# Another placement of the stages between the expert steps in a decoder trunk

### What is the reference?

```python
def peer(x, w_query, sub_keys, u_emb, v_emb):
    ...
        s1, i1 = lax.top_k(sc[:, :, 0], K)
        s2, i2 = lax.top_k(sc[:, :, 1], K)
        ...
        top_s, pos = lax.top_k(cand, K)
        eidx = jnp.take_along_axis(cidx, pos, axis=-1)
        g = jax.nn.softmax(top_s, axis=-1)
        u = u_emb[eidx]
        hval = jax.nn.gelu(jnp.einsum('thkd,td->thk', u, xb, preferred_element_type=jnp.float32), approximate=False)
        w = (g * hval).astype(xb.dtype)
        return jnp.einsum('thk,thkd->td', w, v_emb[eidx])
...
for i in range(DEPTH):
    mix = diff_attention(...) if i % N_MIXERS == 0 else swa_attention(...)
    x = layer_norm(DN_ALPHA * x + mix, ln1_g[i], ln1_b[i])
    x = layer_norm(DN_ALPHA * x + peer(x, pk_w_query[i], pk_sub_keys[i], pk_u[i], pk_v[i]), ln2_g[i], ln2_b[i])
```

### What was edited?

Only the table `BETWEEN` differs. For each engine the same stages are named in the same order, but about 250 of the entries have a step number one to five higher or lower. The part for the last window block and the last routing (window block 3, block 7), with `-` before and `+` after:

```diff
     "pe": {
-        194: [("turn", 6), ("keys_values", 3)],
-        195: [("queries", 3, 0), ("queries", 3, 1), ("turn_keys", 3)], 197: [("turn_queries", 3)],
-        200: [("window_scores", 3)], 202: [("turn_exps", 3)], 204: [("window_values", 3)], 206: [("turn_output", 3)],
-        207: [("output", 3, 0), ("output", 3, 1)], 210: [("turn", 7)],
-        211: [("route_queries", 3, 0), ("route_queries", 3, 1)], 213: [("turn_route_queries", 3)],
-        214: [("route", 7)],
+        194: [("turn", 6), ("keys_values", 3), ("queries", 3, 0), ("queries", 3, 1), ("turn_keys", 3)],
+        195: [("turn_queries", 3), ("window_scores", 3)], 200: [("turn_exps", 3)], 201: [("window_values", 3)],
+        202: [("turn_output", 3)], 203: [("output", 3, 0)], 205: [("output", 3, 1)], 208: [("turn", 7)],
+        209: [("route_queries", 3, 0)], 210: [("route_queries", 3, 1), ("turn_route_queries", 3)],
+        211: [("route", 7)],
...
     "act": {
-        195: [("keys_twice", 3)], 197: [("copy_queries", 3), ("keys_raw", 3)], 202: [("window", 3)],
-        204: [("copy_exps", 3)], 207: [("copy_output", 3)], 209: [("root", 7)], 211: [("copy_turned", 7)],
-        212: [("repeat_tokens", 7, 0)], 213: [("copy_route_queries", 3)],
-        214: [("route_queries", 3), ("repeat_tokens", 7, 1)], 215: [("route", 7)],
+        198: [("copy_queries", 3), ("keys_raw", 3)], 200: [("window", 3)], 201: [("copy_exps", 3)],
+        203: [("copy_output", 3)], 207: [("root", 7)], 209: [("copy_turned", 7)], 211: [("repeat_tokens", 7, 0)],
+        212: [("copy_route_queries", 3)], 213: [("route_queries", 3)], 214: [("repeat_tokens", 7, 1), ("route", 7)],
...
     "dve": {
-        195: [("route", 6, 9)], 200: [("keys_values", 3), ("queries", 3)], 202: [("window", 3)],
-        207: [("window_values", 3)], 209: [("add_window", 3), ("moments", 7)], 210: [("norm", 7)],
-        216: [("route", 7, 0), ("route", 7, 1)], 217: [("route", 7, 2)], 218: [("route", 7, 3)],
-        221: [("route", 7, 4)], 223: [("route", 7, 5), ("add_sums", 6), ("moments", 8)], 225: [("route", 7, 6)],
+        195: [("choose", 3), ("route", 6, 9)], 200: [("keys_values", 3), ("queries", 3), ("window", 3)],
+        203: [("window_values", 3)], 208: [("add_window", 3), ("moments", 7)], 210: [("norm", 7)],
+        216: [("route", 7, 0), ("route", 7, 1), ("route", 7, 2)], 218: [("route", 7, 3)], 219: [("route", 7, 4)],
+        223: [("route", 7, 5), ("add_sums", 6), ("moments", 8)], 224: [("route", 7, 6)], 225: [("norm", 8)],
```

Two earlier parts of TensorE's table that the prediction speaks of:

```diff
-        12: [("values", 4)],
-        13: [("first_queries", 1, 0), ("first_queries", 1, 1)], 16: [("turn_exps0", 5)],
-        18: [("values", 5), ("turn_first_queries", 1)], 20: [("route", 1)], 21: [("scores", 6)],
+        7: [("mix", 1), ("turn_exps0", 4)], 11: [("turn_first", 1), ("scores", 5), ("values", 4)],
+        12: [("first_queries", 1, 0)], 15: [("first_queries", 1, 1), ("turn_exps0", 5)],
+        16: [("values", 5), ("turn_first_queries", 1)], 17: [("route", 1)], 18: [("scores", 6), ("turn_out", 4)],
...
-        85: [("first_queries", 4, 0), ("first_queries", 4, 1), ("turn_out", 10)], 86: [("turn_out", 11)],
+        82: [("values", 11), ("turn_first", 4), ("first_queries", 4, 0), ("first_queries", 4, 1), ("turn_out", 10), ("turn_out", 11)],
```

More of the change, by code:

```diff
@@ L73 @@
[L73 to L77, removed]
@@ L84 @@
[L84 to L88, removed]
@@ L89 @@
[L89 to L94, removed]
@@ new lines @@
+        22: [("turn_out", 5)], 26: [("scores", 7)], 27: [("turn_exps0", 6), ("mix", 2)], 30: [("values", 6)],
+        36: [("scores", 8)], 37: [("turn_exps0", 7), ("turn_first", 2), ("values", 7)],
+        40: [("first_queries", 2, 0), ("first_queries", 2, 1), ("turn_out", 6)],
+        43: [("turn_first_queries", 2), ("turn_out", 7)], 44: [("route", 2), ("mix", 3)], 46: [("scores", 9)],
+        48: [("turn_exps0", 8)], 50: [("values", 8)], 53: [("scores", 10)], 55: [("turn_first", 3)],
+        58: [("turn_exps0", 9)], 60: [("first_queries", 3, 0)],
@@ new lines @@
+        62: [("first_queries", 3, 1), ("values", 9), ("turn_first_queries", 3)], 64: [("turn_out", 8)],
+        66: [("turn_out", 9)], 67: [("scores", 11)], 69: [("mix", 4)], 70: [("turn_exps0", 10), ("values", 10)],
+        73: [("route", 3)], 76: [("turn_exps0", 11)],
+        82: [("values", 11), ("turn_first", 4), ("first_queries", 4, 0), ("first_queries", 4, 1), ("turn_out", 10), ("turn_out", 11)],
+        84: [("mix", 5)], 89: [("turn", 0)],
+        90: [("keys_values", 0), ("queries", 0, 0), ("queries", 0, 1), ("turn_first", 5)], 92: [("turn_keys", 0)],
@@ new lines @@
+        94: [("turn_queries", 0)],
+        95: [("first_queries", 5, 0), ("first_queries", 5, 1), ("window_scores", 0), ("turn_exps", 0)],
+        97: [("window_values", 0)], 100: [("turn_output", 0)], 101: [("output", 0, 0)], 102: [("output", 0, 1)],
+        104: [("queries", 1, 0)], 105: [("queries", 1, 1)], 107: [("turn", 1), ("route_queries", 0, 0)],
+        110: [("route_queries", 0, 1), ("turn_route_queries", 0), ("route", 4)], 115: [("turn_queries", 1)],
+        131: [("turn", 2)], 132: [("keys_values", 1)], 134: [("window_scores", 1)],
@@ new lines @@
+        136: [("turn_exps", 1), ("window_values", 1)], 138: [("turn_output", 1)], 139: [("output", 1, 0)],
+        140: [("output", 1, 1)], 141: [("turn_keys", 1)], 142: [("turn", 3)], 144: [("route_queries", 1, 0)],
+        145: [("route_queries", 1, 1)], 147: [("turn_route_queries", 1)], 148: [("route", 5)], 160: [("turn", 4)],
+        161: [("keys_values", 2)], 165: [("queries", 2, 0), ("queries", 2, 1)],
+        166: [("turn_keys", 2), ("turn_queries", 2)], 168: [("window_scores", 2)], 169: [("turn_exps", 2)],
@@ new lines @@
+        170: [("window_values", 2)], 171: [("turn_output", 2)], 172: [("output", 2, 0), ("output", 2, 1)],
+        175: [("turn", 5)], 177: [("route_queries", 2, 0), ("route_queries", 2, 1)],
+        178: [("turn_route_queries", 2), ("route", 6)],
+        194: [("turn", 6), ("keys_values", 3), ("queries", 3, 0), ("queries", 3, 1), ("turn_keys", 3)],
+        195: [("turn_queries", 3), ("window_scores", 3)], 200: [("turn_exps", 3)], 201: [("window_values", 3)],
+        202: [("turn_output", 3)], 203: [("output", 3, 0)], 205: [("output", 3, 1)], 208: [("turn", 7)],
@@ L103 @@
+        209: [("route_queries", 3, 0)], 210: [("route_queries", 3, 1), ("turn_route_queries", 3)],
+        211: [("route", 7)],
     },
     "act": {
[L105 to L140, removed]
-        192: [("root", 6), ("route_exp", 6, 1)], 193: [("offer", 3)], 194: [("copy_turned", 6)],
@@ L142 @@
[L142 to L147 removed]
+        2: [("copy_exps0", 3)], 4: [("take", 3), ("head_root", 1)], 5: [("copy_out", 2)],
@@ new lines @@
+        7: [("copy_out", 3), ("exps", 4)], 9: [("root_first", 1)], 11: [("route_exp", 0, 1)],
+        14: [("copy_exps0", 4), ("take", 4), ("copy_first", 1)], 15: [("exps", 5)], 17: [("copy_exps0", 5)],
+        19: [("join_first_queries", 1), ("take", 5), ("copy_first_queries", 1), ("repeat_tokens", 1, 0), ("head_root", 2), ("route", 1), ("repeat_tokens", 1, 1)],
+        21: [("route_exp", 1, 0)], 22: [("copy_out", 4)], 23: [("repeat_tokens", 1, 2), ("copy_out", 5), ("exps", 6)],
+        27: [("repeat_tokens", 1, 3)], 29: [("copy_exps0", 6)], 35: [("take", 6)],
@@ new lines @@
+        36: [("exps", 7), ("root_first", 2)], 37: [("copy_exps0", 7)], 39: [("route_exp", 1, 1)],
+        40: [("copy_first", 2), ("take", 7), ("head_root", 3)],
+        43: [("join_first_queries", 2), ("copy_out", 6), ("copy_out", 7), ("copy_first_queries", 2)],
+        44: [("exps", 8)], 47: [("route", 2)], 49: [("root_first", 3), ("repeat_tokens", 2, 0)],
+        51: [("copy_exps0", 8)], 52: [("route_exp", 2, 0), ("take", 8), ("exps", 9), ("repeat_tokens", 2, 1)],
+        53: [("repeat_tokens", 2, 2)], 56: [("copy_first", 3)], 60: [("copy_exps0", 9)],
@@ new lines @@
+        63: [("join_first_queries", 3), ("repeat_tokens", 2, 3), ("route_exp", 2, 1)],
+        64: [("take", 9), ("copy_first_queries", 3)], 65: [("head_root", 4), ("exps", 10), ("copy_out", 8)],
+        70: [("copy_out", 9)], 71: [("copy_exps0", 10), ("take", 10)], 74: [("exps", 11)], 77: [("root_first", 4)],
+        80: [("copy_exps0", 11), ("route", 3), ("repeat_tokens", 3, 0)],
+        82: [("take", 11), ("repeat_tokens", 3, 1), ("copy_first", 4), ("head_root", 5)], 83: [("route_exp", 3, 0)],
@@ new lines @@
+        112: [("route_queries", 0), ("repeat_tokens", 4, 0)], 113: [("route", 4)], 116: [("repeat_tokens", 4, 1)],
+        122: [("repeat_tokens", 4, 2), ("repeat_tokens", 4, 3), ("fade", 1), ("route_exp", 4, 0)], 131: [("root", 2)],
+        133: [("copy_turned", 2)], 135: [("route_exp", 4, 1)], 136: [("window", 1)], 137: [("copy_exps", 1)],
+        139: [("keys_twice", 1), ("copy_output", 1)], 142: [("keys_raw", 1)], 143: [("root", 3)],
+        145: [("copy_turned", 3), ("repeat_tokens", 5, 0), ("repeat_tokens", 5, 1)], 147: [("copy_route_queries", 1)],
```

(66 more changed lines are left out.)

33 lines of the change are left out of this document (8 added, 25 removed).

### What did one profiled run look like?

How to read it: one execution, slowest core, us unless ns; L and a number is a source line. 1 busy time by engine, 2 the same in 40 slices (tenths; PEclk the granted TensorE clock), 3 DMA queues, 4 the chain that set the end, 5 groups by cost and what they waited for, 6 DMA issues and landing times.

```text
span 991.5 us, 15393 instructions; the slowest of 8 cores (975.4 to 991.5 us)
## 1 busy us (share of the span) xinstructions
PE 567.5 (57%) x5546; PEld 281.3 (28%) x5546; DVE 638.4 (64%) x1742; ACT 448.9 (45%) x1121; POOL 297.7 (30%) x263
## 2 busy tenths in 40 slices
PE   8899984565464466442655544653566367533332
PEld 7788751221221122111422202310232023200000
DVE  3666227857875877545755678477675886696344
ACT  3775335745663654633333533462345345452222
POOL 0000002433343433322133443333433344334330
PEclk9899996775786576657756755685758565755555
DMA  8556537999999999999999899999999989789995
GB/s 221 185 192 198 184 120 245 307 339 344 331 332 340 339 338 320 323 317 340 330 332 322 268 323 340 339 330 339 331 334 333 342 284 317 248 281 334 339 344 188
DMA packets 49772, 295.30 MB, mean 298 GB/s; under 512 B 8216, under 2 KB 9760, under 8 KB 18720
## 3 DMA queue, kind: packets, MB, share of 16 engines
q0 software_dynamic: 36864, 251.68, 75.7%
q1 hardware_dynamic: 12832, 42.63, 13.6%
HBM read 310.54 MB, written 0.52 MB: 314 GB/s over the span
## 4 chain that ended last, share of the span: by engine, by line
DMA 34%; PE 23%; DVE 20%; ACT 12%; issue 8%; another core or an unknown queue 1%; POOL 1%; SPq 0%; POOLq 0%; DVEq 0%; ACTq 0%
DMA ring<-in_pk_uv,ew_eidx 32%; PE accA L837 6%; DVE ring L1540 5%; DVE accB L1540 2%; DMA da_w<-in_da_w 2%; ACT ew_gelu L1244 2%; ACT L1244 2%; PE cb L980 2%; PE cb L716 2%; ACT ew_diag L1248 1%; ACT ew_xrep L1234 1%; PE accA L613 1%; PE cb L676 1%; PE cb L995 1%
## 5 line engine op out<-in xcount | busy, mean ns | idle before, releaser
L575 POOL DMA_INDIRECT ring<-in_pk_uv,ew_eidx x256 | 296.9, 1160 | 669.6 <-PE accA L837 458.3
L837 PE MATMUL accA<-ring,ew_diag 128*32 128x256 f32 x2048 | 237.2, 553 | 347.1 <-ACT ew_diag L1248 339.0
L1540 DVE SCALAR_TENSOR_TENSOR ring<-ring,ew_xrep 128x1024 f32<-128x1024 f32 x192 | 232.5, 1223 | 150.6 <-DMA ring<-in_pk_uv,ew_eidx 149.3
L1244 ACT ACTIVATE ew_gelu<-sel,ew_h 128x32 f32<-128x32 f32 x256 | 81.8, 319 | 335.0 <-DVE ring L1540 243.5
L837 PEld LDWEIGHTS accA<-ring,ew_diag 128*32 128x32 f32 x2048 | 54.1, 131 | 500.1 <-ACT ew_diag L1248 443.0
L1540 DVE SCALAR_TENSOR_TENSOR accB<-ring,ew_xrep 128x1024 f32<-128x1024 f32 x64 | 78.8, 1232 | 45.5 <-DMA ring<-in_pk_uv,ew_eidx 43.7
L1248 ACT ACTIVATE ew_diag<-ew_gelu,ew_gates 128x32 f32<-128x32 f32 x256 | 82.3, 321 | 9.2
L1234 ACT ACTIVATE ew_xrep<-ew_x 32x256 f32<-32x256 f32 x128 | 52.8, 413 | 3.5 <-issue 1.8
L1548 DVE TENSOR_TENSOR da_whl<-da_w,da_whl 128x1024 fp32r<-128x1024 f32 x24 | 29.3, 1220 | 23.3 <-ACT da_whl L1072 23.3
L1244 ACT ACT_TABLE_LOAD x32 | 41.1, 1283 | 0.6
L1072 ACT ACTIVATE da_whl<-da_w 128x1024 fp32r<-128x1024 f32 x24 | 25.5, 1061 | 21.3 <-DMA da_w<-in_da_w 21.0
(11 more groups left out here) (267 smaller groups left out, 1024.6 us busy)
## 6 DMA issues: line engine op xcount, KB each, us to landing
da_w<-in_da_w SPq DMA_DIRECT2D x24, 512.0 KB, 4.6
ew_sw_w<-in_sw_w SPq DMA_DIRECT2D x8, 640.0 KB
da_wo<-in_da_w_o SPq DMA_DIRECT2D x8, 512.0 KB, 5.6
ring<-in_pk_uv,ew_eidx POOLq DMA_INDIRECT x256
ew_wo<-in_sw_w_o SPq DMA_DIRECT2D x8, 512.0 KB
ew_wq<-in_pk_wq SPq DMA_DIRECT2D x8, 512.0 KB
ew_wq<-in_pk_wq SPq DMA_DIRECT2D x1, 3072.0 KB, 10.6
da_x_stage<-in_x_t SPq DMA_DIRECT2D x4, 512.0 KB, 9.7
```

Of the source, the lines that this page charges most:

```text
L575: pool.indirect_dma_start(out=ring[s % RING], out_offset=None, in_=a["pk_uv"], in_offset=bass.IndirectOffsetOnAxis(ap=eidx[:, m % 2, k:k + ...
L837: pe.matmul(accA[quad, m % 2, 0:W], diag[:, s % 4], ring[s % RING][:, D:][:, cols], start=(k == 0), stop=(k == STEPS - 1)).then_inc(pv_don ...
L1244: act.activation(spread[:, s % 4], sel[:], ACT.Gelu, scale=h[:, m % 2, at]).then_inc(gelu_done, 1)
L1540: dve.scalar_tensor_tensor(out=u_times_x, in0=u, scalar=1.0, in1=xrep[:, b], op0=ALU.mult, op1=ALU.mult, accum_out=h[:, b, k:k + 1]).then_ ...
```

### How fast was the old version?

| | |
|---|---|
| time, median of 3 (lowest to highest) | 994.74 us (989.75 to 995.18) |
| profiled execution: its time, its span | 993.27 us, 991.5 us (core 5; all cores 975.4 to 991.5) |
| busy share of the span: TensorE matmul, VectorE, ScalarE, GpSimd | 57%, 64%, 45%, 30% |
| gathers (software queue) | 251.68 MB, 75.7% of 16 DMA engines' span |
| GpSimd's wait for the sums of TensorE that free ring slots | 458.3 us in 164 waits |
| GpSimd's wait for indices after the first gather | 4.8 us in 2 waits |
| gathers on the chain that ended last | 32% of the span |

### What did the forecast say?

The prediction took the kernel, where the table acts, to be bound by its gathers (256 indirect DMAs into six ring slots). It summed 994.7 - 7 + 3 to about 991 us, 80% range 978 to 1002 us.

### Did it help?

The edit cost 1.0% of the run time.

The changed kernel takes 1003.14 us, the median of 22 executions (998.73 to 1014.18), against 993.46 us for the kernel before in 22 executions beside it: ratio 1.0101, 95% interval 1.0086 to 1.0116. It is slower by about 10 us. The profiled execution has a span of 1003.7 us on core 2, its slowest; for the kernel before it is core 5. Medians here are over all executions of a kernel, while ratios and their intervals leave out the few in which the cores of a die show a lower granted clock, so a ratio can differ a little from that of the medians.

A forecast was written before the change was run, and what follows sets the result against it.

The forecast's parts named there:

- That the table acts only where the stream already ran dry: From 570 to 785 us, DMA engines busy 0.99: a moved stage changes only which engine idles; only dry stretches can move.
- The gains: Steps 209 and 216: shorter VectorE waits for output projection and scores, indices two steps earlier for GpSimd; some 7 us gained.
- The hold before the scores: Step 195: TensorE stands before window_scores(3), sums 196 to 200 wait 3 to 5 us more, partly hidden; counted 3 us.
- The inversions before step 190: Steps 11 to 17 and 82: TensorE up to three steps ahead of stages it needs; risk of 2 us each.
- The sum for the other side: Slower case: hold at 195 costs 5 us, inversions at 11 to 17 and 82 2 us each, gains absorbed; 1002 us.

The follow-up runs named there:

- early part: All entries below step 190 as changed, those from 190 on as in the kernel before: 995.81 us against 990.28 us, ratio 1.0053.
- late part: All entries from step 190 on as changed, those below 190 as in the kernel before: 994.53 us against 991.72 us, ratio 1.0032.

### Why was the prediction wrong?

Forecast were 991 us as the likeliest, 978 to 1002 us as the range, and 0.23 for slower by over 0.5%. Measured were 1003.14 us against 993.46 us, 1.0% slower, so both the direction and the range missed.

**The main cause.** TensorE's last window stages were moved ahead of the sums that free the ring slots, and in the changed kernel this place makes it 10.0 us later from step 200 to 204 (mean of the cores), of which earlier results behind it give back 4 us. A second loss, 4.5 us by step 200, comes from the placements before step 190; its mechanism is open. With what the two add together they make the 11.1 us by which the profiled execution, mean of the cores, is late at step 252.

In this stretch the kernel is bound by its stream of gathers (256 indirect transfers, one for each expert step), and a gather can be issued only when TensorE's sum has freed one of six slots. Around steps 195 to 203 the change draws the stages of the last attention window together so that TensorE stands in front of them instead of in front of the sums: it reaches the window's scores right after the sum of step 195, while VectorE makes their inputs at its step 200. TensorE waited 5.07 us there, the sums of 196 to 200 ran in one burst behind it, GpSimd waited 9.66 and 7.12 us, and the DMA engines, mean of the cores, stood idle 13.1 us between steps 199 and 206 against 3.0 us before. All entries from step 190 on, changed alone, reproduced these two waits (8.86 and 7.12 us). Four of TensorE's stages, changed alone (the window's query projection, the turns of its keys and queries, and its scores), cost 7.6 us (997.90 us, ratio 1.0075, 1.0050 to 1.0100).

**That the table acts only where the stream already ran dry: a step that failed.** The prediction put at nothing the stretch from 570 to 785 us, in which the DMA engines were busy 0.99, since a stage moved there would change only which engine idles. The early loss arose inside it: steps 172 to 184 ran from 732 to 772 us on core 5, and there the DMA engines, mean of the cores, stood idle 4.2 us in the changed kernel against 0.8 us. With the entries below 190 changed alone, the DMA share of core 2 from 725 to 760 us fell from 0.99 to 0.83. So a full stream was no protection here. What holds is that the work stayed the same, with busy times within 9 us.

**The gains, forecast at 7 us from earlier output projection and routing scores of the last block: the mechanism was right, the term too large.** VectorE's 4.61 us wait for the projection fell to 0.26 us and the 4.88 us for the scores vanished (means of the 8 cores: 4.6 to 0.1 us and 3.9 to 0.0 us). DMA idle time fell by 4.2 us in steps 213 to 220 and by 0.7 us in 206 to 213, 4.9 us in all, and between steps 204 and 212 the kernel regained 4.0 us of its lag (3.8 us by step 220). Two waits of VectorE were counted nearly whole; that gathers in flight had covered part of each is the likely reason, but no run shows it.

**The hold before the scores, forecast at 3 us: the mis-sized step that decides the sign.** The prediction named the place and the mechanism, TensorE standing at step 195 before scores whose inputs VectorE makes at its step 200, sized the delay of the sums at 3 to 5 us and then took 3 us, as gathers in flight would hide some. It measured +10.0 us from step 200 to 204, and 7.9 us with only the four stages changed that the prediction had in view. The sums of 196 to 200 ended 9.3 to 10.2 us later after their own dot products (means of the 8 cores), not 3 to 5: the row used for the size was the start of VectorE's key products at 813.91 us, but the scores also need the end of its query rotation, 819.31 us in the same trace, and VectorE's step 201 comes only after that and, in the changed table, after its window stage too. Little was hidden: on core 2 the DMA engines moved nothing from 816.0 to 819.6 us and next to nothing from 825 to 828 us (shares 0.00 and 0.03). With the measured terms in place the late sum is +10 - 4 = +6 us where -7 + 3 was forecast.

**A second hold in the same place was not seen at all.** When the same four stages of TensorE were put back in the changed table, the kernel still took 999.17 us (ratio 1.0096), and in its trace ScalarE's exponentials, moved from step 202 to 200, waited 8.56 us for VectorE and TensorE's transposes waited 5.92 us for them. The two holds overlap and don't add: DMA idle time in steps 199 to 206 was 11.6 us with the first alone, 10.1 us with the second, 13.1 us with both, 3.0 us with neither. With both taken out it was 5.3 us and the loss from step 200 to 204 1.2 us, but with the stages behind in new places the idle time of steps 206 to 213 was 4.7 us higher than before, and the time was 999.09 us (ratio 1.0103, 1.0054 to 1.0151): no gain that can be measured. So that the holds cause the late loss rests on the runs that bring it in and on this one trace, not on a time won back. The window stage of VectorE and ScalarE moved alone to 200 cost nothing measurable (992.26 us, ratio 1.0019, 0.9992 to 1.0046), so the second hold needs more of the changed entries; TensorE's window stages moved up with it are the likely ones, which was not tried.

**The inversions before step 190, forecast only as a risk at steps 11 to 17 and 82, 2 us each: wrong place, and the size agrees by luck.** The entries below 190 alone cost 0.53% (995.81 us, ratio 1.0053, interval 1.0029 to 1.0078). In their trace the lag sits at -0.9 us at step 160 and +4.1 us at step 200, and DMA idle time in steps 172 to 184 is 5.3 us against 0.8 us before. At steps 11 to 17 the changed kernel fell back from -1.4 us at step 14 to +5.7 us at step 22, but by step 64 it was at -0.8 us; DMA idle time in steps 8 to 20 rose by 1.2 us. At step 82 the named stages did no lasting harm: at step 88 the changed kernel was 7.6 us ahead, and by step 112 this was gone. What in the early part makes the loss at 172 to 184 stays open. Its trace shows the same kind of hold: the sums of steps 171, 172 and 173 end 5.7, 3.6 and 10.3 us later after their dots, behind the values and the output projection of the third window. The projection of that window, moved alone ahead of the sum of step 173, was within noise (992.22 us, ratio 1.0017, 0.9993 to 1.0041) and held the sum of 173 alone; the values ahead of the sum of 171 were not tried, and the granted clock over steps 172 to 184, 0.67 against 0.72, is a rival that no run excludes.

**The sum for the other side.** The prediction's way to a slower kernel adds up to 994.7 + 5 + 2 + 2 = 1003.7 us, not to the 1002 us that it gives and takes as the end of its range. The measured 1003.14 us lies there, but the 10.0 us of the hold less 4 us of gains and the 4.5 us from another place made it, so this is luck and not foresight.

**The sum.** Early part 0.53% and late part 0.32%, each measured alone, make 0.85%; the change measured 1.01% (0.86 to 1.16). By the traces, at step 252, 4.5 + 4.1 = 8.6 us against 11.1 us for both. So the loss has two parts of similar size that stay to the end, with some 2 us that the single runs don't resolve. The late part is small by itself only because its own 4 us of gain lie behind a loss of 8.5 us.

### What carries over to other kernels?

In a kernel of in-order streams tied by a ring of slots, look for the engine that frees the slots and ask of each stage in its order how many steps ahead of its producer's position it stands; five steps ahead with six slots drained the stream here (7.6 us with these stages alone), and each such place must be priced to the end of the producer's work, not its start. A stretch in which the transfers never pause deserves the same question. Moving a chain of dependent stages together, on all engines at once, puts the whole chain's latency ahead of one step's work; spread over a few more steps, as in the kernel before, the same stages left the DMA engines idle 3.0 us where it was 13.1 us. And when one edit reproduces a loss, undo it in the changed kernel as well: here the loss remained, and the trace showed a second hold behind it.

### What did the runs show of the hardware?

In the windows of 30 us or more read for this case in which the DMA share was 0.97 or more, the engines moved 309 to 350 GB/s, in the kernel before as in the changed ones; from 570 to 785 us on core 5 it was 334 GB/s before and 328 GB/s after, at shares of 0.99 and 0.97. The placement of the stages changed how long such stretches last far more than the rate in them. The Trainium skill, page "DMA: Bandwidth & Descriptors", section Where 436 GB/s comes from, puts the HBM limit for one core at about 358 GB/s. These windows stay below it, by 2 to 14%; what sets their rate was not tested.
